# Sample states: spread values on TensorE, key multiply on VectorE, decay on ScalarE, twelve state buffers

### What does this kernel compute?

```python
# q,k: (B,H,L,dk); v: (B,H,L,dv); s0: (B,H,dk,dv); for a decode sample L is 1
# S = exp(g) * S_prev + k^T v ; o = q S
S_new = jnp.exp(Glast)[:, :, 0, :, None] * S + jnp.einsum('bhcd,bhce->bhde', kd, vi)
# GLA: 4 heads, dk 128, dv 256, a decay for every key dimension
# RetNet: 4 heads, dk 256, dv 256, one constant decay (gamma) for a head
# 128 decode samples; the new states are outputs, and o goes on into the trunk
```

### Which lines change?

TensorE no longer makes outer products. Its stationary operand is one column of the identity matrix, repeated 128 times, so that a matmul puts the values of one sample into all 128 partitions. One issue of two matmuls fills the bank with the values of two samples, that is of two RetNet tiles or of one GLA tile. ScalarE multiplies the old state by the decay, in place, up to two tiles ahead. VectorE multiplies the spread values by the key, a scalar for each partition, and adds the scaled state, in two instructions of 128x256. The transposed keys (`kst`) and the masked keys are gone. There are twelve state buffers for units 0 to 6 and six for unit 7.

```diff
-        self.n_sbuf = 6 if ns else 0
+        self.n_sbuf = 12 if ns else 0
...
-        out[0] += [("go", k), ("kst", k)]
+        out[0].append(("go", k))
...
+        buf_of = [g % 12 if g < g0[7] else g % 6 for g in range(g0[8])]
...
 TensorE
-                elif kind == "kst":
-                    w.wait_ge(sn_ready, g0[k])
-                    for dt in range(nd):
-                        ins = pe.matmul(ps[7][0:NS, dt * 128:(dt + 1) * 128], lhsT=KTt[kb][dt][:, 1024:T_OWN], rhs=IDB, start=True, stop=True)
-                    ins.then_inc(kst_done, 1)
...
-                    if j < n_smp(R, k):
-                        g = g0[k] + j
-                        w.wait_ge(kst_ready, k + 1)
-                        w.wait_ge(km_ready, g + 1)
-                        w.wait_ge(sn_ready, g)
+                    if j < n_smp(R, k) and (nd == 1 or j % 2 == 0):
+                        w.wait_ge(sn_ready, g0[k] + j)
+                        s0 = j if nd == 2 else 2 * j
                         for x in range(2):
-                            lh = KM[g % 2][:, x * 128:(x + 1) * 128]
-                            ins = pe.matmul(ps[7][:, x * 256:(x + 1) * 256], lhsT=lh, rhs=VS[kb][:, 8, :], start=True, stop=True)
-                        ins.then_inc(outer_done, 1)
+                            ins = pe.matmul(ps[7][:, x * 256:(x + 1) * 256], lhsT=IDB[:, s0 + x:s0 + x + 1].broadcast_to([128, 128]), rhs=VS[kb][:, 8, :], start=True, stop=True)
+                        ins.then_inc(spread_done, 1)
...
 ScalarE
+            def scale_state(k, j):
+
+                g = g0[k] + j
+                br, h = UNITS[k]
+                w.wait_ge(s0_in[buf_of[g]], 16 * nth_use(g))
+                st_g = S0[buf_of[g]]
+                if br:
+                    act.activation(out=st_g, in_=st_g, func=AF.Copy, scale=GAMMA[h]).then_inc(s0_scaled, 1)
+                else:
+                    w.wait_ge(e_pre, h + 1)
+                    act.activation(out=st_g[:, 0:256], in_=st_g[:, 0:256], func=AF.Copy, scale=EGS[h % 2][:, 2 * j:2 * j + 1])
+                    act.activation(out=st_g[:, 256:512], in_=st_g[:, 256:512], func=AF.Copy, scale=EGS[h % 2][:, 2 * j + 1:2 * j + 2]).then_inc(s0_scaled, 1)
...
-                elif kind == "smp" and 1 <= it[2] <= n_smp(R, k):
+                elif kind == "smp":
+                    for j in range(0 if it[2] == 0 else it[2] + 2, min(it[2] + 3, n_smp(R, k))):
+                        scale_state(k, j)
+                    if not 1 <= it[2] <= n_smp(R, k):
+                        return
...
 VectorE
                     for dt in range(nd):
+                        scale_rows(KF[:, dt, :], KTt[k % 2][dt][:, 1024:T_OWN], 1.0 / 16 if br else 1.0)
...
-                    if j + 1 < n_smp(R, k):
-                        key_mask(k, j + 1)
-                    w.wait_ge(outer_done, g + 1)
-                    w.wait_ge(s0_in[g % n_buf], 16 * (g // n_buf + 1))
-                    if br:
-                        dve.scalar_tensor_tensor(out=S0[g % n_buf], in0=S0[g % n_buf], scalar=GAMMA[h], in1=ps[7][:, 0:512], op0=ALU.mult, op1=ALU.add).then_inc(sn_ready, 1)
-                    else:
...
+                    w.wait_ge(qm_ready, k + 1)
+                    w.wait_ge(s0_scaled, g + 1)
+                    w.wait_ge(spread_done, v0[k] + (j // 2 if br else j) + 1)
+                    st_g = S0[buf_of[g]]
+                    for x in range(2):
+                        v, key = ((j % 2) * 256, KF[:, x, j:j + 1]) if br else (x * 256, KF[:, 0, 2 * j + x:2 * j + x + 1])
+                        ins = dve.scalar_tensor_tensor(out=st_g[:, x * 256:(x + 1) * 256], in0=ps[7][:, v:v + 256], scalar=key,
+                                                       in1=st_g[:, x * 256:(x + 1) * 256], op0=ALU.mult, op1=ALU.add)
+                    ins.then_inc(sn_ready, 1)
...
 SyncE
-                    past = g - 2
-                    if past >= 0 and past + n_buf < g0[8]:
-                        w.wait_ge(sn_out[past % n_buf], 16 * (past // n_buf + 1))
-                        w.wait_ge(snb_ready, past + 1)
-                        load_states(past + n_buf)
+                    for _ in range(2):
+                        if loaded < g0[8] and held_before(loaded) <= g - 2:
+                            past = held_before(loaded)
+                            if past >= 0:
+                                w.wait_ge(sn_out[buf_of[past]], 16 * nth_use(past))
+                                w.wait_ge(snb_ready, past + 1)
+                            load_states(loaded)
+                            loaded += 1
```

More of the change, by code:

```diff
@@ L407, in build_program @@
     cso_in = sem("cso_in"); csp_in = sem("csp_in")
-    s0_in = [sem("s0_in%d" % i) for i in range(6)]
-    sn_out = [sem("sn_out%d" % i) for i in range(6)]
+    s0_in = [sem("s0_in%d" % i) for i in range(12)]
+    sn_out = [sem("sn_out%d" % i) for i in range(12)]
     state_out = sem("state_out"); y_out = sem("y_out")
@@ L425, in build_program @@
     e_log = sem("e_log"); cumsum_ready = sem("cumsum_ready"); e_pre = sem("e_pre"); e_ready = sem("e_ready"); e_ones = sem("e_ones")
-    kst_done = sem("kst_done"); kst_ready = sem("kst_ready"); km_ready = sem("km_ready"); qm_ready = sem("qm_ready")
-    outer_done = sem("outer_done"); sn_ready = sem("sn_ready"); snb_ready = sem("snb_ready"); os_done = sem("os_done")
+    s0_scaled = sem("s0_scaled"); qm_ready = sem("qm_ready")
+    spread_done = sem("spread_done"); sn_ready = sem("sn_ready"); snb_ready = sem("snb_ready"); os_done = sem("os_done")
     gate_ready = sem("gate_ready")
@@ L463, in program @@
         O_SMALL = place[0]
-        O_S0 += [] if PRE else [room(2048) for i in range(2)]
+        O_S0 += [] if PRE else [room(2048) for i in range(2)] + [O_HTP + 16 * T_OWN + 2048 * i for i in range(6)]
         O_SNB = [room(1024) for i in range(2)]
-        O_KM = [room(512) for i in range(2)]
-        O_KST = room(512)
+        O_KF = room(256)
         O_SBF = [room(1024) for i in range(2)]
@@ L517, in program @@
         SNB = [Hv(o, 512) for o in O_SNB]
-        KM = [Hv(o, 256) for o in O_KM]
-        KST = Hv(O_KST, 256)
+        KF = Fv(O_KF, 64).rearrange("p (d s) -> p d s", d=2)
         SBF = [Hv(o, 512) for o in O_SBF]
@@ L551, in program, with nth_use, held_before @@
         g0 = [NS * k if k <= 4 else 4 * NS + NS // 2 * (k - 4) for k in range(9)]
+        v0 = [16 * k if NS else 0 for k in range(9)]
         LK = R.last_kv
         n_buf = R.n_sbuf
-        def uses(j):
-            return len(range(j, g0[8], n_buf))
+        buf_of = [g % 12 if g < g0[7] else g % 6 for g in range(g0[8])]
+        def nth_use(g):
+            return buf_of[:g + 1].count(buf_of[g])
+        def held_before(g):
+            return max([x for x in range(g) if buf_of[x] == buf_of[g]], default=-1)
         kv_at = {}
@@ L922, in step @@
                 nd = n_dt(k)
[L923 to L927, removed]
+                if kind == "ktp":
                     keys(it, CST[:, C_DKP + h * 8 + it[2]:C_DKP + h * 8 + it[2] + 1] if br else 1.0)
@@ L949, in step @@
                     w.wait_ge(os_done, g - 1)
-                    act.activation(out=SNB[g % 2], in_=S0[g % n_buf], func=AF.Copy).then_inc(snb_ready, 1)
+                    act.activation(out=SNB[g % 2], in_=S0[buf_of[g]], func=AF.Copy).then_inc(snb_ready, 1)
             w.wait_ge(consts_ready, 1)
@@ L972, in scalar @@
                             w.wait_ge(kv_done, N_KV[("kv", k - 2, LK)] + 1)
-                            w.wait_ge(outer_done, g0[k - 1])
+                            w.wait_ge(spread_done, v0[k - 1])
                         if t == 16:
@@ L990, in scalar @@
                     w.wait_ge(x3_done, N_X3[("x3", 6, 8)] + 1)
+                    if it[1] >= 2 and NS:
+                        for j in range(6, 12):
+                            w.wait_ge(sn_out[j], 16 * buf_of.count(j))
                     for b in range(2, 5):
@@ L1051, in scalar @@
                         else:
-                            w.wait_ge(sn_ready, g0[8]); w.wait_ge(x3_done, len(N_X3)); w.wait_ge(outer_done, g0[8]); w.wait_ge(os_done, g0[8]); w.wait_ge(on_ready, len(N_ON))
+                            w.wait_ge(sn_ready, g0[8]); w.wait_ge(x3_done, len(N_X3)); w.wait_ge(spread_done, v0[8]); w.wait_ge(os_done, g0[8]); w.wait_ge(on_ready, len(N_ON))
                             for j in range(n_buf):
-                                w.wait_ge(sn_out[j], 16 * uses(j))
+                                w.wait_ge(sn_out[j], 16 * buf_of.count(j))
                         act.activation(out=MGT[4 * (z % 2) + x][:, 0:n], in_=o, func=AF.Sigmoid).then_inc(emptied[gt.bank[key]], 1)
@@ L1225, in gated @@
                 ins.then_inc(ot_ready, 1)
[L1227 to L1231, removed]
-                else:
-                    scale_rows(KM[g % 2][0:NS, 0:128], KST[0:NS, 0:128], IDF[0:NS, 2 * j:2 * j + 1])
```

(19 more changed lines are left out.)

### What did one profiled run look like?

The page is one execution under the profiler, slowest core; times in us unless marked ns, Lnnn a source line. Parts: engine busy times, 40 slices in busy tenths (PEclk is TensorE's granted clock), DMA queues, the critical chain, the costliest instruction groups (busy, mean ns, idle before and its releaser), DMA issues.

```text
span 2241.7 us, 38589 instructions; the slowest of 8 cores (2185.8 to 2241.7 us)
## 1 busy us (share of the span) xinstructions
PE 2039.8 (91%) x14032; PEld 1364.3 (61%) x14032; DVE 796.2 (36%) x1862; ACT 526.4 (23%) x1150; POOL 89.7 (4%) x161
## 2 busy tenths in 40 slices
PE   4887878777888899999999999999999999999996
PEld 3564645555666665666666566666666666666655
DVE  5446464655554544222224611221113111311147
ACT  3142323344554442111112200000000000000045
POOL 2000000000000000000000000000000000000000
PEclk8998989999999999999999999999999999999998
DMA  8385666766666564354564343443334432443254
GB/s 228 78 218 169 190 187 170 207 167 191 176 169 167 149 156 81 78 113 91 99 143 76 57 76 57 78 87 60 75 71 84 76 76 51 91 77 72 51 95 156
DMA packets 87246, 262.91 MB, mean 117 GB/s; under 512 B 9184, under 2 KB 15600, under 8 KB 74096
## 3 DMA queue, kind: packets, MB, share of 16 engines
q0 software_dynamic: 21488, 132.21, 33.0%
q1 hardware_dynamic: 65568, 128.17, 17.3%
HBM read 333.56 MB, written 58.98 MB: 175 GB/s over the span
## 4 chain that ended last, share of the span: by engine, by line
PE 83%; DVE 8%; issue 3%; DMA 3%; ACT 2%; DVEq 0%; ACTq 0%; POOLq 0%; SPq 0%; POOL 0%
PE ps L601 51%; PE ps L813 19%; PE ps L800 5%; PE ps L624 3%; PE ps L736 2%; DMA arena<-sr 1%; DVE arena L1299 1%; DVE arena L1118 1%; DMA arena<-w_rec 1%; PE ps L747 1%; DVE arena L1391 1%; DVE arena L1155 0%; DVE arena L1212 0%; DVE arena L1302 0%; ACT arena L901 0%
## 5 line engine op out<-in xcount | busy, mean ns | idle before, releaser
L601 PE MATMUL ps<-arena 128*128 128x352 bf16 x7728 | 1204.0, 316 | 8.4 <-DMA arena<-w_rec 7.1
L601 PEld LDWEIGHTS ps<-arena 128*128 128x128 bf16 x7728 | 761.3, 99 | 412.7 <-issue 11.0
L813 PE MATMUL ps<-arena 128*128 128x352 bf16 (+3 forms) x2880 | 432.0, 313 | 5.6 <-DVE arena L1412 4.0
L813 PEld LDWEIGHTS ps<-arena 128*128 128x128 bf16 x2880 | 281.2, 98 | 157.4 <-issue 8.9
L1412 DVE TENSOR_TENSOR arena<-arena,ps 128x352 bf16<-128x352 f32 x132 | 68.7, 521 | 545.7 <-PE ps L601 545.7
L1092 ACT ACTIVATE arena<-ps 128x352 f32<-128x352 f32 x132 | 61.2, 464 | 795.9 <-PE ps L601 795.9
L1373 DVE TENSOR_TENSOR arena<-arena,ps 128x352 f32<-128x352 f32 (+3 forms) x240 | 125.0, 521 | 259.9 <-PE ps L813 259.8
L736 PE MATMUL ps<-arena 128*128 128x256 bf16 x384 | 75.3, 279 | 93.7 <-DVE arena L1299 86.0
L624 PE MATMUL ps<-arena 128*128 128x256 bf16 (+1 forms) x1152 | 148.8, 286 | 0.0
L950 ACT ACTIVATE arena<-arena 128x512 bf16<-128x512 f32 x192 | 119.1, 623 | 59.9 <-DVE arena L1299 55.0
L624 PEld LDWEIGHTS ps<-arena 128*128 128x128 bf16 (+1 forms) x1152 | 116.1, 102 | 21.0 <-issue 1.8
(11 more groups left out here) (106 smaller groups left out, 981.3 us busy)
## 6 DMA issues: line engine op xcount, KB each, us to landing
arena<-sr SPq DMA_DIRECT2D x128, 256.0 KB, 3.8
rs<-arena SPq DMA_DIRECT2D x128, 256.0 KB, 3.4
arena<-w_rec POOLq DMA_DIRECT2D x28, 1024.0 KB, 9.5
arena<-w_fd POOLq DMA_DIRECT2D x32, 704.0 KB, 7.2
arena<-w_fg POOLq DMA_DIRECT2D x20, 1024.0 KB, 7.8
arena<-w_fu POOLq DMA_DIRECT2D x20, 1024.0 KB, 10.1
arena<-sg SPq DMA_DIRECT2D x64, 256.0 KB, 3.4
gs<-arena SPq DMA_DIRECT2D x64, 256.0 KB, 3.3
```

Of the source, the lines that this page charges most:

```text
L601: ins = pe.matmul(o, lhsT=wv[:, kt, c0:c0 + m], rhs=h[:, kt, :], start=kt == 0, stop=kt == KT - 1)
L813: ins = pe.matmul(o, lhsT=wv[:, kt, (nt % 2) * 128:(nt % 2) * 128 + 128], rhs=MT[:, kt, t0:t1], start=kt == 0, stop=kt == nk - 1)
```

### How long did it take before?

| what | value |
|---|---|
| time, median of 3 runs | 2239.25 us (2237.26 to 2241.78) |
| the profiled execution's own time | 2243.25 us |
| its span (core 6, the slowest) | 2241.7 us |
| span and mean granted clock, core 6 | 2241.7 us, 0.973 |
| span and mean granted clock, core 7 | 2185.8 us, 0.994 |
| spans of the even cores | 2231.3 to 2241.7 us |
| spans of the odd cores | 2185.8 to 2188.3 us |
| core 6 busy | PE 91%, DVE 36%, ACT 23% |
| VectorE idle for a state load at L1299 | 9.6 us, 3 times |
| state tiles on an even core | 128 RetNet, 64 GLA |
| landing of a state load, median and longest | 3.8 us, 11.4 us |

### What did the forecast say?

The prediction took TensorE to bound the kernel, with even cores ending last. Their gain of 14 + 48 - 20 + 8, about 50 us, gave roughly 2190 us; the likeliest time was set at 2197 us, range 2187 to 2224.

### Did it help?

The edit hardly moved the run time (-0.47%).

The changed kernel takes 2228.3 us (median of 5 runs) against 2239.25 us (median of 5), a ratio of 0.9953 with a 95% interval of 0.9935 to 0.9971: faster by about 11 us, half a per cent, where 42 us were forecast. The even cores still end last, at 2221.6 to 2226.8 us; the odd cores end at 2188.3 to 2189.5 us.

The account below looks back on a forecast made before the run.

Parts of the forecast that it names:

- What bounds the kernel, and where: Whole kernel: TensorE bounds it and even cores end last, 2241.7 us for core 6 against 2185.8 us for core 7.
- a floor near 2187 us: Odd cores, which have no samples: they do not change and hold the time at 2187 us or above.
- The wait at the bank falls from 93.7 to about 45 us: TensorE's outer product waiting for VectorE to empty bank 7: only every second tile waits, a gain of some 48 us.
- Part of it moves to the bfloat16 copy; 20 us are given back: ScalarE, working in order: part of the wait moves to its bfloat16 copy and the projection banks, 20 us lost.
- 128 fewer matmuls give 14 us: RetNet spreads on TensorE: 128 of 384 matmuls go, each about 0.11 us, a gain of 14 us.
- A granted clock nearer 1.00 may add 8 us: TensorE on the even cores: it idles less, so its granted clock rises, a possible gain of 8 us.
- More buffers are worth a few us: State loads: more buffers take away three late loads, a few us at TensorE.
- The strongest way to be slower: ScalarE's scalings, each waiting for a load, delay copies and bank emptying: 115 us against 62 gained, about 2290 us; slower 0.08.

### Why the forecast missed: the wait moved from the bank to the copy

The forecast was 2197 us with a range of 2187 to 2224 us, and the kernel took 2228.3 us. The direction was right; the size, 42 us forecast against 11 us, was not. The even cores were to gain about 50 us: 14 from fewer matmuls, 48 from the wait at the PSUM bank, 8 from the clock, less 20 given back at later steps. Numbers below are of core 2 and its sample stage, unless said otherwise: the stretch from 110 us on in which the samples' states are worked on, 737.7 us long before and 730.9 us after. The steps:

- **What bounds the kernel, and where.** Even cores end last, by TensorE waiting in the sample stage. Right: after this stage the kernels take the same time within 2.3 us, and the odd cores, forecast as a floor near 2187 us, stayed at 2188 to 2190 us.
- **The wait at the bank falls from 93.7 to about 45 us.** It fell further, from 91.8 to 26.5 us (on core 6, whose 93.7 us the forecast took, to 26.4 us), so 65 us of wait went where 48 were forecast.
- **Part of it moves to the bfloat16 copy; 20 us are given back.** This is the step that failed. The product that needs the copy had waited 0.2 us before and waits 57.7 us after. Another 9 us came up where the transposes of the keys wait for scaled outputs (8.7 us before, 17.8 us after), and nothing of note at the projection banks (0.4 us). The mechanism was named, ScalarE's order, but its size was more than three times as large, and so the whole gain at the bank was given back. Before the change, the wait at the bank also kept TensorE behind the copies: the outer product of a tile needed VectorE's update of the tile before, and for RetNet tiles the copy was ready 2.2 us (median) before its product started. With this hold gone it is 1.0 us, and 45 times of 192 TensorE comes first. In all 45 waits VectorE had updated the tile 0.7 to 8 us before TensorE began to wait; what was late is the copy, in 35 of them (49.9 of 57.7 us) directly behind a scaling in ScalarE's order.
- **128 fewer matmuls give 14 us.** They gave nothing by themselves. TensorE's busy time in the stage fell by 10 us, its idle time rose by 3, and the stage became 7 us shorter; with the removed matmuls issued again the kernel took 2227.7 us, against 2228.3 us.
- **A granted clock nearer 1.00 may add 8 us.** It did not rise: 0.96 over the stage before, 0.95 after, as TensorE idled as much as before. With the product one item later, where the wait for the copy did go, it was 0.98.
- **More buffers are worth a few us.** They are worth 69 us to this change: with six buffers it took 2297.4 us. With six, ScalarE, which scales two tiles ahead and in order, waited 44 times for a load, 96.1 us in all, and with twelve once, 1.5 us; so the move of the decay needs more than six (between six and twelve nothing was tried). They were not in the sum. The strongest way to be slower (each scaling waits for a load and delays the rest of ScalarE, about 2290 us) is the mechanism that six buffers bring. That its time comes so near is luck: it was added up from 0.6 us of delay at each of 192 tiles, and not from waits for loads.

The main cause of the small gain is that TensorE, freed at the bank, now waits for the bfloat16 copy (57.7 us): the distance of two items between a tile and the product that reads its copy is too short for ScalarE's queue, in which the copy stands behind a scaling and behind the copy of the running state. Moving only that product one item later, with a third copy buffer and every tile in its slot, gave 2189.1 us (ratio to the kernel before 0.9776, interval 0.9737 to 0.9815): the wait for the copy went from 57.7 to 3.2 us, with ScalarE's work as it was, and the stage became 57.7 us shorter. The odd cores, at 2184.9 to 2186.0 us, now end last. So the work on ScalarE matters by when its results are due. What the scaling contributes to the lateness was measured from two sides: with the copy put ahead of the scaling the kernel took 2209.5 us, and without any scaling 2193.2 us, though 36.8 us of wait for the copy remained in it. Of those, 30.4 us (20 of 31 waits) are waits in which the copy stands directly behind ScalarE's copy of the running state, and VectorE's update of the tile was done before every one of the 31. What moving the copy of the running state would give was not tried.

Of the two accounts that were set against each other, the scaling ahead of the copy and a late update by VectorE, the first holds in part: the order of the two instructions was worth about 19 us. The second does not hold for the tile's own update. VectorE comes in by another way: the copy of the running state, ahead in ScalarE's queue, waited 24.1 us in all for VectorE, 3.6 us of them inside TensorE's waits for the copy; what this costs was not tried. The Trainium skill's page "PSUM — Partial Sum Buffer", section "Engine vs sequencer instructions", says that ScalarE's and VectorE's queues are strictly first in, first out; the 19 us gained by swapping two instructions, and the 45 late copies, each of which started 1.2 us or more after its tile's update had ended while other work of ScalarE stood ahead of it, agree.

### What carries over to other kernels?

When a wait that paces an engine is taken away, list the waits that it was hiding: here the product, with 0.2 us of idle time before, came to have the most of all TensorE's steps (57.7 us), and a forecast must ask of each later step how early its input will be there, not how long it waited so far. When work moves onto an engine that runs in order, give its results more distance to their reader and its inputs more buffers in the same change; the first, one item more to the reader, was worth 39 us here, and the second, twelve state buffers for six, 69 us. To find who is late, follow one wait back through the queue: here the copy's input had been ready each time, and it was the queue in front of the copy that was long. And when distance is added, keep all other positions: the same extra item with the tiles spread anew over the slots left the kernel at 2230.1 us, because the wait at the bank came back (67.2 us).

### What did the runs show of the hardware?

A wait can cost more than its own length. Behind a wait of 2.67 us a group of 16 matmuls of 352 columns took 4.90 us at a granted clock of 0.50 (1.2 GHz), and 2.55 us at 1.00 (2.4 GHz) where no wait stood ahead of it. With the product one item later, idle time fell by 33 us and the time of the same matmuls by another 24 us, the granted clock of the stage rising from 0.95 to 0.98. The Trainium skill's page "TensorE: Matmul & The Clock Gate", section "What's actually happening", describes a gate that runs TensorE at 1.2 GHz when it has been idle and at 2.4 GHz when it is busy; the two levels, 0.50 over the group of 4.90 us and 1.00 over that of 2.55 us, agree. When the clock falls is not told by one wait. In the kernel before, on core 2, a longer wait was followed by a group at full speed:

```profile
286.88 0.38 PE L736 MATMUL ps<-arena 128*128 128x256 bf16 x2 [2.92 <-DVE arena L1299]
287.32 2.55 PE L601 MATMUL ps<-arena 128*128 128x352 bf16 x16
```

Nor is it told by the sum of idle time: without the scalings TensorE idled 104.5 us in the stage and its matmuls took 587.5 us at 0.96; with the product one item later it idled 100.3 us and they took 572.9 us at 0.98.

More buffering left the traffic as it was (262.9 MB before and after), but transfers took longer to land: on core 2 the median of a RetNet state load went from 4.0 to 4.6 us, and that of a store from 3.6 to 4.5 us. With six buffers in the changed kernel they were 3.6 and 3.3 us. The longer landings cost little here: ScalarE waited 1.5 us for RetNet loads and 4.3 us for GLA loads.
